# Splitting the HGRN level products into 32 x 32 corners, each in a quarter of TensorE's columns

**Trace summary.** One profiled execution on the slowest core, in us unless ns is written; L12 is line 12 of the kernel. 1 busy time (PEld: TensorE's weight loads), 2 busy tenths in 40 slices (PEclk: granted clock), 3 DMA queues, 4 the chain that ended last, 5 costly groups with the idle time before them and its releaser, 6 DMA issues.

```text
span 2701.8 us, 39499 instructions
## 1 busy us (share of the span) xinstructions
PE 2694.5 (100%) x14364; PEld 2284.8 (85%) x14364; DVE 1980.5 (73%) x2648; ACT 1451.4 (54%) x2058; POOL 158.7 (6%) x97
## 2 busy tenths in 40 slices
PE   9999999999999999999999999999999999999999
PEld 8888888888888888888888888888888888888888
DVE  6776757777776776677777788567777768885677
ACT  5456555445446555544545667554454466765543
POOL 0000000000000000000000222000000012210000
PEclk9999999999999999999999999999999999999999
DMA  7555444555565445555555554446555654544553
GB/s 238 188 185 189 136 163 165 202 186 195 187 206 186 141 156 180 179 194 180 199 190 183 190 168 156 146 152 207 194 179 194 214 180 148 167 161 150 178 191 135
DMA packets 315425, 481.84 MB, mean 178 GB/s; under 512 B 15408, under 2 KB 196144, under 8 KB 315056
## 3 DMA queue, kind: packets, MB, share of 16 engines
q1 hardware_dynamic: 315024, 480.23, 53.4%
q10 hardware_dynamic: 288, 0.07, 0.0%
HBM read 479.20 MB, written 1.05 MB: 178 GB/s over the span
## 4 chain that ended last, share of the span: by engine, by line
PE 96%; DVE 3%; ACT 1%; issue 0%; POOL 0%; DVEq 0%; ACTq 0%
PE bank L371 50%; PE bank L567 22%; PE bank L565 11%; PE bank L476 5%; PE bank L921 2%; PE bank L949 1%; PE bank L390 1%; DVE w_low L333 1%; PE bank L1603 1%; PE bank L1671 0%; PE bank L941 0%; PE bank L1637 0%; PE bank L1596 0%; PE bank L1150 0%; PE bank L1082 0%; DVE sb_keep L1373 0%
## 5 line engine op out<-in xcount | busy, mean ns | idle before, releaser
L333 DVE TENSOR_TENSOR w_low<-raw,w_high 128x2048 fp32r<-128x2048 f32 x435 | 1022.2, 2351 | 398.2 <-ACT w_high L328 397.9
L328 ACT ACTIVATE w_high<-raw 128x2048 fp32r<-128x2048 f32 x435 | 831.3, 1912 | 481.6 <-PE bank L565 242.3
L371 PE MATMUL bank<-w_high,xT_parts 128*128 128x512 f32 x2304 | 745.5, 396 | 0.0
L567 PE MATMUL bank<-xT_parts,w_high 128*128 128x512 f32 x2560 | 619.3, 391 | 0.0
L567 PEld LDWEIGHTS bank<-xT_parts,w_high 128*128 128x128 f32 x2560 | 472.7, 188 | 92.6 <-DVE w_low L333 0.2
L371 PEld LDWEIGHTS bank<-w_high,xT_parts 128*128 128x128 f32 x2304 | 432.7, 188 | 90.3 <-issue 0.7
L371 PE MATMUL bank<-w_low,xT_parts 128*128 128x512 f32 x1152 | 448.8, 390 | 0.0
L565 PEld LDWEIGHTS bank<-xT_parts,w_low 128*128 128x128 f32 x2560 | 334.5, 191 | 16.6
L565 PE MATMUL bank<-xT_parts,w_low 128*128 128x256 f32 x2560 | 339.4, 282 | 0.0
L663 ACT ACTIVATE siluT<-gateT 128x256 f32<-128x256 f32 x160 | 66.9, 418 | 408.1 <-DVE gateT L722 407.7
L371 PEld LDWEIGHTS bank<-w_low,xT_parts 128*128 128x128 f32 x1152 | 216.7, 188 | 42.3
(11 more groups left out here) (304 smaller groups left out, 2807.3 us busy)
## 6 DMA issues: line engine op xcount, KB each, us to landing
raw<-in_w_in SPq DMA_DIRECT2D x288, 512.0 KB, 4.5
raw<-in_ffn_w_in SPq DMA_DIRECT2D x176, 512.0 KB, 4.5
raw<-in_ffn_wd SPq DMA_DIRECT2D x88, 512.0 KB, 4.1
raw<-in_ffn_w_out SPq DMA_DIRECT2D x88, 512.0 KB, 4.1
raw<-in_ffn_wg SPq DMA_DIRECT2D x86, 512.0 KB, 3.8
raw<-in_ffn_wu SPq DMA_DIRECT2D x86, 512.0 KB, 4.7
raw<-in_w_out SPq DMA_DIRECT2D x32, 512.0 KB, 4.4
raw<-in_w_branch_a SPq DMA_DIRECT2D x16, 512.0 KB, 4.4
```

The source lines that it names most:

```text
L328: nc.scalar.activation(wh[slot][:], raw[slot][:], ACT.Copy).then_inc(high_done[slot], 1)
L333: nc.vector.tensor_tensor(wl[slot][:], raw[slot][:], wh[slot][:].bitcast(F32), ALU.subtract).then_inc(low_done[slot], 1)
L371: mm = pe.matmul(o[:, 0:n], x[:, rows], w[slot][:, col + j * n:col + (j + 1) * n], start=start and first, stop=stop and last)
L567: mm = pe.matmul(bank[:], wh[s][:, w], xhl[:, kt, :, :], start=kt == 0, stop=False, skip_group_check=True)
```

**Timings so far.**

| | before |
|---|---|
| median of 3 runs | 2703.35 us |
| profiled execution: time | 2703.6 us |
| profiled execution: span | 2701.8 us |
| PE (TensorE matmul) busy | 2694.5 us, 100% |
| PEld (TensorE weight load) busy | 2284.8 us, 85% |
| DVE (VectorE) busy | 1980.5 us, 73% |
| ACT (ScalarE) busy | 1451.4 us, 54% |
| POOL (GpSimd) busy | 158.7 us, 6% |
| matmul records on PE | 14364 |
| granted TensorE clock, all 40 slices | 9 tenths or more of full speed |

**Reference program.**

```python
def step(state, inp):
    qc, kc, vc, gc = inp
    gcum = jnp.cumsum(gc, axis=2)
    diff = gcum[:, :, :, None, :] - gcum[:, :, None, :, :]
    decay = jnp.exp(jnp.where(causal, diff, -jnp.inf))
    attn = jnp.einsum('bhtk,bhsk,bhtsk->bhts', qc, kc, decay)
    o = jnp.einsum('bhts,bhsv->bhtv', attn, vc) + jnp.einsum(
        'bhtk,bhkv->bhtv', qc * jnp.exp(gcum), state)
    ...
```

**Modification.** At levels 0 to 4, and for the diagonal, each head gets four products of 32 x 32, each written to 32 PSUM partitions of its own and placed in the array at the columns of that number (`tile_position=(0, 32 c)`), in place of two of 64 x 64. Level 5 keeps its two products and levels 6 and 7 their one. Every level now adds four to `lev_done`, in place of two, and VectorE's waits count accordingly.

```diff
                     for h in range(4):
                         k, q = kT[:, 4 * hf + h, cs], qT[:, 4 * hf + h, cs]
-                        for c in range(2):
-                            part = slice(c * HD, (c + 1) * HD)
-                            pe.matmul(wk[1][part, h * P + c * HD:h * P + (c + 1) * HD], k[:, part], q[:, part], start=True, stop=True)
+                        for c in range(4):
+                            part = slice(c * 32, (c + 1) * 32)
+                            pe.matmul(wk[1][part, h * P + c * 32:h * P + (c + 1) * 32], k[:, part], q[:, part], start=True, stop=True,
+                                      tile_position=(0, c * 32))
                 pe.wait_ge(A_done, at2(lay, NHG, n + 1))
                 for h in range(4):
                     o, late = wk[0][:, h * P:(h + 1) * P], qlt[:, h, :]
                     if lev >= LEVELS - 2:
                         mm = pe.matmul(o, Av[:, h, :], late, start=True, stop=True)
-                        if h >= 2:
-                            mm.then_inc(lev_done, 1)
+                        mm.then_inc(lev_done, 1)
                         continue
-                    for c in range(2):
-                        part = slice(c * HD, (c + 1) * HD)
-                        o2, late2 = [x.rearrange("p (t s) -> p t s", t=TT)[:, :, c * HD // 2:(c + 1) * HD // 2] for x in (o[part], late)]
-                        mm = pe.matmul(o2, Av[:, h, part], late2, start=True, stop=True)
-                        if h == 3:
+                    wide = 32 if lev < 5 else HD
+                    for c in range(P // wide):
+                        part = slice(c * wide, (c + 1) * wide)
+                        o2, late2 = [x.rearrange("p (t s) -> p t s", t=TT)[:, :, c * wide // 2:(c + 1) * wide // 2] for x in (o[part], late)]
+                        mm = pe.matmul(o2, Av[:, h, part], late2, start=True, stop=True, tile_position=(0, c * wide))
+                        if h >= 4 - wide // 32:
                             mm.then_inc(lev_done, 1)
...
-                    dve.wait_ge(lev_done, at2(lay, 2 * NHG, 2 * n))
+                    dve.wait_ge(lev_done, at2(lay, 4 * NHG, 4 * n))
...
-                        dve.wait_ge(lev_done, at2(lay, 2 * NHG, 2 * n + 2))
+                        dve.wait_ge(lev_done, at2(lay, 4 * NHG, 4 * n + 4))
```

**Effect.** The edit hardly moved the run time (-0.19%).

The changed kernel takes 2698.19 us (median of 18 runs, 2697.89 to 2698.72) against 2703.43 us of the kernel before, run beside it (18 runs, 2702.75 to 2704.12): 5.24 us less, a ratio of 0.9981 with a 95% interval from 0.9974 to 0.9987. The profiled execution spans 2696.9 us against 2701.8, and the granted TensorE clock is 1.0 of full speed in both. TensorE's matmuls are busy for 2688.9 us in place of 2694.5, with 14812 records in place of 14364. Its weight loads go from 2284.8 to 2280.1 us; the busy time of VectorE, ScalarE and GpSimd moves by 0.5 us or less.

The account below looks back on a forecast made before the run. The prediction took TensorE to bound the kernel: with two records still at work at a time the batches change nothing, plus about 1 us guessed for record starts and signals, giving 2704.5 us, range 2697.5 to 2715.

Parts of the forecast that it names:

- TensorE sets the end: Whole kernel: the chain of waits that ended last is 96% PE, so small matmuls' time reaches the end almost whole.
- two stay at work at a time: Diagonal and level batches: two records still work at once, pitch 14 ns, 0.45 us a batch, so nothing changes; taken as likeliest.
- The discarded alternative: 28 small-product batches: four quarters at once, pitch 7 ns, 0.22 us off each, 6 us in all, 2697; faster by over 0.2%: 0.2.
- The 1 us guessed: Small-product batches: about 1 us more for starting twice as many records and four signals, not two, at each level's end.
- The strongest rival: 28 small-product batches: 28 ns is any record's start cost; 0.45 us more each, 12.5 us, 2716 us; slower by over 0.2%: 0.37.
- Nothing on VectorE: VectorE: its reads, masks and copies stay as they are, so no change was expected there.

**Why the prediction was wrong.**

**Main cause: the four quarters of the array's columns work at once.** The 32 x 32 records start 8.4 ns apart, where the 64 x 64 ones, two at a time in the two halves, started 28 ns apart. The small products stand in tails, between two units of large matmuls. The higher rate takes 0.39 us off each of the 8 tails that hold the diagonal and a level, and 0.23 us off each of the 12 with one of the levels 0 to 4 alone, 5.9 us of the TensorE chain that sets the end; about 0.5 us come back as a longer wait, and the kernel took 5.24 us less (2698.19 against 2703.43 us). It is shown by order alone: with the same products of the same size, one quarter after the other, the kernel took 2709.02 us, slower than before the change; with two quarters in turn 2700.92; with all four in turn 2698.19. Each quarter of the columns writes 32 PSUM partitions of its own, so the order changes both together; no run tells which of the two has to be free.

**Right in the main: TensorE sets the end.** What the batches lose or gain in its chain, less the longer wait of 0.5 us, comes out at the end to 0.2 us: 5.4 us by the chain and 5.24 measured for the change, 10.8 and 10.8 for one quarter after the other against four in turn, 2.7 and 2.7 for two in turn, and 0.6 to 0.7 and 0.7 for a kernel with only the diagonal in quarters. In the changed kernel it no longer holds everywhere: the chain's share of TensorE falls from 96% to 94%, and that of VectorE rises from 3% to 4%.

**Wrong, the step that failed: "two stay at work at a time".** The prediction read from the trace before that two products were at work at once, one in each half, and took as likeliest that it would remain two, as it would if a product's second record had to follow its first before the next quarter may begin. That would have made the pitch 14 ns and the change worth nothing. The pitch before could not tell this from four at once: with two halves both give 28 ns. The starts before could, and the prediction did not look at them: two matmuls start within the first 0.02 us of a batch, and then none for about 0.1 us. Had a product's second record to follow its first before the other half may begin, the first record would have started alone. (The trace does not name the half. That the two lie in different ones is argued from the run with one quarter after the other, where a quarter took a record only every 0.03 us.) In the changed kernel the first four matmuls start within 0.04 us, so none held up the next quarter. With one quarter after the other, a later product in the next quarter even starts ahead of the last three records of the earlier one (1525.03 us against 1525.06, 1525.09 and 1525.12). A record waits for its own quarter, about 0.03 us, not for the record ahead of it in the program.

The Trainium skill's page "TensorEngine Tiling (Array Packing)" says under "Key Properties" that tiles operate independently, and that different ones can load weights and multiply in parallel; the runs agree, 8.4 ns against 22.6 by order alone. The Trainium skill's page "TensorE: Matmul & The Clock Gate" says, under "The mechanism" of its part on packing small matmuls, that matmuls start and end strictly in program order. These traces show starts out of order across quarters, and the measurement decides.

**The discarded alternative was the good one.** The prediction priced four at once at 7 ns a record, 0.22 us a batch, 6 us in all and 2697 us, and gave being faster by over 0.2% a chance of 0.2. The measured pitch is 8.4 ns, and a batch gave back 0.20 (half of a double tail's 0.39) to 0.23 us. What parts 5.24 from those 6 us is mainly the 0.5 us before level 5. That the time fell by less than 0.2%, for which the prediction gave 0.43, is luck: it meant a change worth nothing, and 5.24 us are 0.19%. Its range, 2697.5 to 2715 us, left out both of its other prices, 2697 and 2716 us; that it holds 2698.19 is owed to 8.4 ns in place of 7 and to the longer wait.

**The 1 us guessed for starting twice as many records and for the doubled signals did not show.** The chain's 5.4 us and the measured 5.24 leave some 0.2 us for it at most.

**The strongest rival, that 28 ns is what any record costs to start, is ruled out** by 8.4 ns. The Trainium skill's page "TensorEngine Tiling (Array Packing)" says under "Instruction Overhead" that a matmul has some 60 cycles of overhead; at 2.4 GHz that is an estimate of 25 ns, and 32 of those in a row would be 0.8 us. A batch here starts its 32 records in 0.26 us, so such a cost, if there is one, is not paid in a row.

**"Nothing on VectorE" was right for its work and wrong for its waits.** Its busy time stays (1980.5 and 1980.0 us), but with TensorE through sooner, level 5 of the first half waits 0.57 us, in place of 0.35, for VectorE's copy of level 4, in two places, 0.5 us in all.

**The gains of the batches do not add up where the width changes.** With only the diagonal in quarters, and the levels left at 64 columns, 8 batches at 0.23 us would be worth 1.8 us. The kernel took 2702.68 us against 2703.42, a difference that its interval (0.9988 to 1.0007) does not part from nothing; the chain of waits makes it 0.6 to 0.7 us. There 0.23 us a batch are won, and 0.14 lost again where the level's products, now of another width than those ahead of them, take 0.61 us in place of 0.47. The Trainium skill's page "TensorEngine Tiling (Array Packing)" says under "Key Properties" that a change of the tiling mode drains the engine; the 0.14 us are in keeping with that, as are the 0.35 us of idle weight loads before each batch behind the large matmuls of a unit.

Settled only in part: why four quarters reach 8.4 ns and not the 7 ns that a quarter of 28 ns would give. In the trace of the changed kernel a quarter starts a record every 31 to 32 ns (the fifth, ninth and thirteenth of the diagonal's batch at 1524.497, 1524.529 and 1524.560 us), thus four quarters one every 7.9 ns; the rest is a pause of 0.03 us after the first four starts of a batch. Why a quarter takes 31 to 32 ns and not 28 stays open; no run was made for it.

**What to carry to other kernels.**

Where small products can be cut to 32 stationary columns without doing more work, put each into a quarter of its own and go through the quarters in turn in the inner loop; in these runs the order alone was worth 10.8 us, twice the gain of the whole change, and the wrong order made the kernel slower than the larger products had been. Give all neighbouring small products the same width, since the step from 32 to 64 columns cost 0.14 us here. When a trace shows two at a time with two places to be, the pitch alone doesn't say what bounds it: look at the first starts of a batch, price the case of four places from the pitch of one, and test it with the order of a loop.

**What the runs showed of the hardware that was not expected.**

- Matmuls in different quarters of the columns do not keep to the program's order at their start: records of a later line started 0.03 to 0.09 us ahead of the last three records of an earlier one. Ends of matmuls are modelled in the profile, so nothing is said on the order in which they end.
- One quarter takes a 32 x 32 float32 record every 0.03 us, with its own weight load each time; four quarters together one every 8.4 ns.
- A batch of 64-column products behind 32-column ones took 0.61 us, behind products of its own width 0.47.
